# A decoder-layer kernel on one core: four projection units on unscaled x, and another order of the projection's units

### Which function is being tuned?

```python
zp = rms_norm(x_prompt, norm1) @ w_in
oa_p, wkv_p, shift_p = rwkv_branch(zp[..., :RW_IN], ...)
q_p, kvc_p, kvs_p, kvw_p, gates_p = nsa_inputs(zp, q_norm, ks_norm, kw_norm)
...
zs = rms_norm(x_sample, norm1) @ w_in
```

### What was edited?

The scale per token (1/rms) is taken out of the first four channel units: they multiply the weights by xg = x * gain, and VectorE multiplies by 1/rms when it empties their PSUM. VectorE adds the eight chunks of squares, so that the matrix of ones is applied once (2 matmuls in place of 16), behind unit 0. hT is made from xg later. Unit order: 4 channel units, 15 token units, 10 channel units. On the sync queue the 30 KB of parameters come first, then x, the first 128 columns of slab 0, the rest of it, and the constants (with the ones) behind those; before, the constants led.

```diff
--- before.py
+++ after.py
@@ -149,6 +149,7 @@
         par = io["par_sb"]
         xT = t("p1_xT", [P, KC, T])
         sq = t("p1_sq", [P, KC, T])
+        xg = t("p1_xg", [P, KC, T])
         rstd = t("p1_rstd", [P, T])
         hT = scr[:, 0:KC * T].rearrange("p (c t) -> p c t", c=KC)
         wgate = scr[:, KC * T:KC * T + 2 * D].rearrange("p (b c n) -> p b c n", b=2, c=KC)
@@ -161,11 +162,11 @@
         gains = t("p1_gains", [P, 3, HD])
         gate = t("p1_gate", [P, NEV, 24])
 
-        slabs = [("T", 512), ("T", 512), ("T", 512), ("T", 160), ("q", 512), ("kvcs", 512), ("kvwg", 280)]
+        slabs = [("T", 512, 0), ("q", 512, 4), ("kvcs", 512, 5), ("kvwg", 280, 6), ("T", 512, 1), ("T", 512, 2), ("T", 160, 3)]
         units = []
-        for s, (kind, width) in enumerate(slabs):
+        for s, (kind, width, src) in enumerate(slabs):
             if kind == "T" and width == 512:
-                units += [(s, "T", 128 * j, 128, 4 * s + j) for j in range(4)]
+                units += [(s, "T", 128 * j, 128, 4 * src + j) for j in range(4)]
             elif kind == "T":
                 units += [(s, "T", 0, 64, 12), (s, "T", 64, 96, 13)]
             else:
@@ -179,47 +180,64 @@
 
             return len(quarters[tok_units[k][1]]) if tok_units[k][2] == 4 else n_stores[tok_units[k][1]]
 
-        nT = len(units) - len(tok_units)
+        FIRST = 4
+        nK = len(tok_units)
         last_of_slab = [max(i for i, u in enumerate(units) if u[0] == s) for s in range(len(slabs))]
 
         wgate_in, gate0 = sem("p1_wgate_in"), sem("p1_gate0")
+        gains_in = sem("p1_gains_in")
         cst_in, const_in, x_in = sem("p1_cst_in"), sem("p1_const_in"), [sem("p1_x_in0"), sem("p1_x_in1")]
         w_ready = [sem(f"p1_w_ready{i}") for i in range(NW)]
         squared, sumsq, h_ready = sem("p1_squared"), sem("p1_sumsq"), sem("p1_h_ready")
         mm_done, evac_act, evac_dve = sem("p1_mm_done"), sem("p1_evac_act"), sem("p1_evac_dve")
         normed, stored = sem("p1_normed"), [sem(f"p1_stored{i}") for i in range(NEV)]
-        h_stored = sem("p1_h_stored")
+        h_stored, w_first = sem("p1_h_stored"), sem("p1_w_first")
+        xg_ready, summed = sem("p1_xg_ready"), sem("p1_summed")
         root_in, root_out = sem("p1_root_in"), sem("p1_root_out")
         dchain, zeroed, gated = sem("p1_dchain"), sem("p1_zeroed"), sem("p1_gated")
 
+        def nth(i):
+
+            return units[i][4] if units[i][1] == "T" else i - FIRST
+
+        def on_act(i):
+
+            return units[i][1] != "T" or (units[i][4] >= FIRST and units[i][4] % 2 == 0)
+
+        def evacs(i):
+
+            return sum(1 for j in range(i + 1) if on_act(j) == on_act(i))
+
         def unit_psum(i):
             u = units[i]
+            k = nth(i)
             if u[1] == "T":
-                return in_halves(PS[0:u[3], (i % 2) * 1024:(i % 2) * 1024 + 1024])
-            k = i - nT
+                return in_halves(PS[0:u[3], (k % 2) * 1024:(k % 2) * 1024 + 1024])
             return PS[0:u[3], 2048 + (k % 2) * 512:2048 + (k % 2) * 512 + u[4]]
 
         def quarter_psum(i):
-            k = i - nT
+            k = nth(i)
             return PS[:, 2048 + (k % 2) * 512:2048 + (k % 2) * 512 + P]
 
         with nc.Block() as block:
             @block.sync
             def _(sp):
-                sp.dma_start(cst[:], io["consts"][:, 0:NCST]).then_inc(cst_in, 16)
+                sp.dma_start(par[:], io["par"]).then_inc(const_in, 16)
                 for i in range(2):
                     cs = slice(i * KC // 2, (i + 1) * KC // 2)
                     sp.dma_start(xT[:, cs], io["xT"][:, cs]).then_inc(x_in[i], 16)
-                sp.dma_start(par[:], io["par"]).then_inc(const_in, 16)
-                sp.dma_start(gains[:], io["gains"]).then_inc(const_in, 16)
-                for s in range(len(slabs)):
+                sp.dma_start(w[:, 0, :, 0:P], io["w_in"][0][:, :, 0:P]).then_inc(w_first, 16)
+                sp.dma_start(w[:, 0, :, P:512], io["w_in"][0][:, :, P:512]).then_inc(w_ready[0], 16)
+                sp.dma_start(cst[:], io["consts"][:, 0:NCST]).then_inc(cst_in, 16)
+                sp.dma_start(gains[:], io["gains"]).then_inc(gains_in, 16)
+                for s in range(1, len(slabs)):
                     if s == 3:
                         sp.wait_ge(h_ready, KC)
                         sp.dma_start(io["h_dram"], hT).then_inc(h_stored, 16)
                     if s >= NW:
                         sp.wait_ge(mm_done, last_of_slab[s - NW] + 1)
-                    wd = slabs[s][1]
-                    sp.dma_start(w[:, s % NW, :, 0:wd], io["w_in"][s]).then_inc(w_ready[s % NW], 16)
+                    kind, wd, src = slabs[s]
+                    sp.dma_start(w[:, s % NW, :, 0:wd], io["w_in"][src]).then_inc(w_ready[s % NW], 16)
                 for u in range(2):
                     sp.dma_start(wgate[:, u], io["w_gates"][u, 0]).then_inc(wgate_in, 16)
                 sp.wait_ge(h_stored, 16)
@@ -272,32 +290,30 @@
 
             @block.tensor
             def _(pe):
-                pe.wait_ge(cst_in, 16)
-                for c in range(KC):
-                    pe.wait_ge(squared, c + 1)
-                    o = slice(c * 128, c * 128 + 128)
-                    nc.tensor.matmul(PS[:, 3072:3584], cst["ones"], sq[:, c, 0:512], start=(c == 0), stop=(c == KC - 1))
-                    last = nc.tensor.matmul(PS[:, 3584:3584 + TSM], cst["ones"], sq[:, c, 512:T],
-                                            start=(c == 0), stop=(c == KC - 1))
-                last.then_inc(sumsq, 1)
                 for i, (s, kind, a, m, b) in enumerate(units):
-                    if i == 0 or units[i - 1][0] != s:
+                    if i == 0:
+                        pe.wait_ge(w_first, 16)
+                    elif i == 1:
+                        pe.wait_ge(w_ready[0], 16)
+                    elif units[i - 1][0] != s:
                         pe.wait_ge(w_ready[s % NW], 16 * (s // NW + 1))
                     out = unit_psum(i)
+                    k = nth(i)
+                    if k >= 2:
+                        before = next(j for j in range(len(units)) if (units[j][1] == "T") == (kind == "T") and nth(j) == k - 2)
+                        pe.wait_ge(evac_act if on_act(before) else evac_dve, evacs(before))
                     if kind == "T":
-                        if i >= 2:
-                            pe.wait_ge(evac_act if i % 2 == 0 else evac_dve, i // 2)
+                        src = xg if k < FIRST else hT
                         for n in range(2):
                             for c in range(KC):
-                                if i == 0 and n == 0:
-                                    pe.wait_ge(h_ready, c + 1)
-                                last = nc.tensor.matmul(out[:, n], w[:, s % NW, c, a:a + m], hT[:, c, n * TH:n * TH + TH],
+                                if n == 0 and k == 0:
+                                    pe.wait_ge(xg_ready, c + 1)
+                                last = nc.tensor.matmul(out[:, n], w[:, s % NW, c, a:a + m], src[:, c, n * TH:n * TH + TH],
                                                         start=(c == 0), stop=(c == KC - 1))
                     else:
-                        k = i - nT
-                        if k >= 2:
-                            pe.wait_ge(evac_act, nT // 2 + k - 1)
                         for c in range(KC):
+                            if k == 0:
+                                pe.wait_ge(h_ready, c + 1)
                             if a == 4:
                                 for j, (at, wd) in enumerate(quarters[kind]):
                                     last = nc.tensor.matmul(quarter_psum(i)[TSM * j:TSM * j + TSM, 0:wd], hT[:, c, TPR:T],
@@ -306,6 +322,12 @@
                                 last = nc.tensor.matmul(out, hT[:, c, a * P:a * P + m], w[:, s % NW, c, 0:b],
                                                         start=(c == 0), stop=(c == KC - 1))
                     last.then_inc(mm_done, 1)
+                    if i == 0:
+                        pe.wait_ge(cst_in, 16)
+                        pe.wait_ge(summed, 1)
+                        nc.tensor.matmul(PS[:, 3072:3584], cst["ones"], sq[:, 0, 0:512], start=True, stop=True)
+                        nc.tensor.matmul(PS[:, 3584:3584 + TSM], cst["ones"], sq[:, 0, 512:T],
+                                         start=True, stop=True).then_inc(sumsq, 1)
                 pe.wait_ge(wgate_in, 32)
                 pe.wait_ge(root_in, 1)
                 for n in range(2):
@@ -330,11 +352,11 @@
                 act.wait_ge(zeroed, 1)
                 for i, (s, kind, a, m, b) in enumerate(units):
                     if kind == "T":
-                        if i % 2 == 0:
+                        if on_act(i):
                             act.wait_ge(mm_done, i + 1)
                             nc.scalar.activation(two(z[0:m, b, 0:T]), unit_psum(i), ACT.Copy).then_inc(evac_act, 1)
```

(44 more changed lines are left out.)

### What did one profiled run look like?

One profiled execution on the slowest core, in us unless ns is written; L12 is line 12 of the kernel. 1 busy time (PEld: TensorE's weight loads), 2 busy tenths in 40 slices (PEclk: granted clock), 3 DMA queues, 4 the chain that ended last, 5 costly groups with the idle time before them and its releaser, 6 DMA issues. The chain is left out here.

```text
span 1546.5 us, 26243 instructions
## 1 busy us (share of the span) xinstructions
PE 1253.2 (81%) x10532; PEld 769.8 (50%) x10532; DVE 505.6 (33%) x1085; ACT 273.1 (18%) x561; POOL 185.6 (12%) x230
## 2 busy tenths in 40 slices
PE   5999989989996387577558999959888887888882
PEld 3885466779994255433236775523333332333330
DVE  2001337925656354466244214411311011011113
ACT  2000144302211122355111002211101011011110
POOL 0000120200000350034220100011101111001100
PEclk9999999999999599699778999979989998899997
DMA  7013112250000680634384862189999999999984
GB/s 317 22 55 118 36 58 70 84 139 8 5 4 32 214 255 13 178 96 161 94 290 146 337 247 113 59 320 377 397 408 412 407 413 402 414 411 404 413 369 183
DMA packets 90922, 327.88 MB, mean 212 GB/s; under 512 B 25049, under 2 KB 59018, under 8 KB 76378
## 3 DMA queue, kind: packets, MB, share of 16 engines
q1 hardware_dynamic: 71338, 293.42, 49.4%
q0 software_dynamic: 10800, 24.12, 4.8%
q10 hardware_dynamic: 8672, 8.74, 1.7%
HBM read 309.44 MB, written 28.85 MB: 219 GB/s over the span
## 5 line engine op out<-in xcount | busy, mean ns | idle before, releaser
L2722 DVE TENSOR_TENSOR e_g<-e_g,PS 64x512 f32<-64x512 f32 x32 | 22.1, 690 | 312.0 <-ACT e_g L2684 312.0
L294 PE MATMUL PS<-scr,p_w 128*128 128x272 f32 (+2 forms) x448 | 105.7, 399 | 6.1 <-DVE scr L369 6.1
L2619 PE MATMUL PS<-big,e_xs 128*64 128x512 f32 x352 | 85.5, 642 | 23.7 <-DMA big<-in_w_exp_up 23.0
L2619 PE MATMUL PS<-first,e_xs 128*64 128x512 f32 x352 | 86.4, 648 | 21.5 <-DMA first<-in_w_exp_up 20.8
L294 PEld LDWEIGHTS PS<-scr,p_w 128*128 128x128 f32 (+2 forms) x448 | 84.0, 188 | 27.4 <-issue 6.9
L2619 PE MATMUL PS<-second,e_xs 128*64 128x512 f32 x320 | 77.9, 643 | 19.2 <-DMA second<-in_w_exp_up 19.2
L907 PE MATMUL PS<-scr 128*128 128x272 f32 x352 | 85.7, 407 | 8.0 <-PEq L2848 5.7
L907 PEld LDWEIGHTS PS<-scr 128*128 128x128 f32 x352 | 69.3, 198 | 23.7 <-issue 8.8
L2558 POOL DMA_INDIRECT xe<-scratch_h_dram,toks x32 | 30.0, 937 | 358.5 <-PE PS L2609 273.4
L306 PE MATMUL PS<-p_w,scr 128*128 128x512 f32 (+1 forms) x192 | 70.7, 529 | 0.0
L2684 ACT ACTIVATE e_g<-PS 64x512 f32<-64x512 f32 x32 | 18.9, 591 | 291.8 <-PE PS L2619 291.8
(11 more groups left out here) (557 smaller groups left out, 2015.6 us busy)
## 6 DMA issues: line engine op xcount, KB each, us to landing
first<-in_w_exp_gate SPq DMA_DIRECT2D x11, 2048.0 KB
first<-in_w_exp_up SPq DMA_DIRECT2D x11, 2048.0 KB
first<-in_w_exp_down SPq DMA_DIRECT2D x11, 2048.0 KB, 24.4
big<-in_w_exp_gate SPq DMA_DIRECT2D x11, 2048.0 KB, 29.0
big<-in_w_exp_up SPq DMA_DIRECT2D x11, 2048.0 KB, 33.4
big<-in_w_exp_down SPq DMA_DIRECT2D x11, 2048.0 KB, 25.4
second<-in_w_exp_up SPq DMA_DIRECT2D x10, 2048.0 KB, 33.2
second<-in_w_exp_gate SPq DMA_DIRECT2D x10, 2048.0 KB, 28.8
```

Source lines behind the costliest of these rows:

```text
L294: last = nc.tensor.matmul(out[:, n], w[:, s % NW, c, a:a + m], hT[:, c, n * TH:n * TH + TH], start=(c == 0), stop=(c == KC - 1))
L2619: last = M(ps, xs[:, b, c, :], w[s][m][:, c * DE:c * DE + DE], start=(c == 0), stop=(c == KC - 1))
L2722: V.tensor_tensor(g[:, b, :], g[:, b, :], psU, ALU.mult).then_inc(h_out, 1)
```

### What were the times without the change?

| what | before |
|---|---|
| time, median of 3 runs (lowest to highest) | 1544.06 us (1543.41 to 1549.11) |
| the profiled execution's own time; its span | 1548.55 us; 1546.5 us |
| PE busy in the span | 1253.2 us (81%) |
| DVE, ACT busy in the span | 505.6 us (33%), 273.1 us (18%) |
| PE busy, from 0 to 11 us | 0.02 of 11.00 us |
| PE busy and granted clock, 11 to 28.5 us | 11.44 of 17.50 us, 0.95 |
| PE busy and granted clock, 28.5 to 47 us | 18.50 of 18.50 us, 0.87 |
| PE busy, each stretch from 47 to 207 us | all of it, clock 1.00 |
| PE and ACT busy, 195 to 207 us (last token units) | 12.00 and 9.36 of 12.00 us |
| PE busy, 215 to 222 us | 2.75 of 7.00 us |

### What was predicted before the run?

TensorE was taken to limit the projection stage once it starts, without a pause from 28.50 to 217.75 us. A gain of 16 us at the start and 3 us at the end sum to 19 us: 1525 us, range 1519 to 1532.

### Faster or slower?

Change in run time: -1.0%.

The changed kernel took 1531.2 us (median of 4 runs, 1528.22 to 1532.28) against 1544.32 us (median of 4, 1543.41 to 1549.11) of the kernel before. The ratio is 0.9897 with a 95% interval of 0.9871 to 0.9923: 1.0% faster, between 0.8% and 1.3%. The two medians lie 13.1 us apart; the ratio times 1544 us gives 15.9 us; the two profiled spans, 1546.5 and 1528.5 us, differ by 18.0 us. The times of one kernel lie up to 5.7 us apart, so neither of the first two is exact; of the 18.0 us, 3.3 us come from a part of the program that is the same in both kernels, as is shown further down. 1525 us was forecast, within 1519 to 1532.

The account below looks back on a forecast made before the run.

Parts of the forecast that it names:

- The start: First channel matmul of the projection stage at 11 us, 17.5 us earlier; gain 16 us.
- the norm chain would be hidden: Squares, root and reciprocal move behind units 0 and 1: 1/rms near 28 us, hT near 36 us, before token units near 44.
- The slow clock of the first microseconds: The slow clock at TensorE's start is paid in either version.
- The ones matmuls: Matmuls with the matrix of ones inside TensorE's projection block, said to cost about 1.3 us.
- the token units between keep their own eviction pace: Mid projection stage: token units keep their eviction pace; a channel unit of over 7 us absorbs ScalarE's backlog after the last.
- way to end slower: Token units wait for ScalarE and VectorE, some 1.5 us in each of 15, plus stalled unit 2: 1553 us; slower 0.02.
- The end: Projection stage's end: with channel units last only the barrier is left, about 2.7 us instead of 5.71; gain 3 us.
- the following stage shifts as a whole: The stage after the projection was said to move earlier as a whole; no separate size given.

### Why was the prediction right, and where it missed?

The forecast was 1525 us (1519 to 1532), as the sum of a start 17.5 us earlier, less 1.3 us for the matmuls with the matrix of ones, and 3 us at the end of the projection stage. Measured were 1531.2 us against 1544.32 us, a ratio of 0.9897 (0.9871 to 0.9923).

**Main cause: TensorE starts on the projection at 11.26 us in place of 28.50 us.** TensorE limits that stage, so its start carries through. With the new start alone and the units in their old order, the kernel had a ratio of 0.9912 (0.9874 to 0.9951) to the kernel before, as much as the whole change within the intervals; with the new order of units alone the ratio was 1.0007 (0.9980 to 1.0035), nothing. At a mark some 110 us into the next stage, the load of the recurrent state, the first came 15.8 us earlier than before, the second 1.05 us later, and the whole change 14.7 us earlier. Of the 17.2 us, 3.4 us come from sending x ahead of 1517 KB of constants (with the constants put back at the head of the queue the first matmul started at 14.68 us) and 13.8 us from the rest: units that need no norm, with their first 128 columns of weights sent ahead of the slab. What that split is worth by itself was not run; some 3.8 us by an estimate from the pace of x.

**The start, forecast at 11 us: right.** So was the claim that the norm chain would be hidden: it still ends near 27 us, and TensorE pauses for it nowhere. The slow clock of the first microseconds was paid as before: the first unit took 10.0 us where the three behind it took 22.25 us together. The ones matmuls held TensorE for 1.0 us, not 1.3; a slow phase at the start that was 0.3 us longer makes up the rest.

**That the token units between keep their own eviction pace: this step failed, by 2.5 us.** The new order puts a 2048 KB weight load beside the last stores of keys and values. They landed in 7.2 us, not 2.0 us, ScalarE waited for the buffer and TensorE 2.51 us for ScalarE. With that load issued later, the stores landed in 2.0 us, the wait was gone and the next stage started at 203.22 us in place of 205.43 us. The forecast had named such waits in its way to end slower, 1.5 us in each of 15 units; one unit in 15 had it.

**The end, forecast as 3 us with 2.7 us left for the barrier: the mechanism was right, the size low.** The 2.7 us were an estimate from no row. The pause at the barrier fell from 5.71 to 1.10 us, a gain of 4.6 us, and was 6.36 us with the new start and the old order. Start, ones matmuls with the longer slow phase, wait and end add up to 17.2 - 1.3 - 2.5 + 4.6 = 18.0 us, and that is how much earlier the next stage starts (205.43 in place of 223.46 us).

**That the following stage shifts as a whole: this step failed, and it is why less than 18 us was left.** TensorE's clock had its slow phase behind the 5.7 us pause, on the next stage's first merge-gate unit (16 matmuls), which has slack. With that pause gone the slow phase came behind the next pause, 5.2 us long, on two gate units that the low-rank matmuls wait for: 17.9 us for both in place of 14.9 us. Of 18.0 us, 14.4 us reached the first sigmoid on those results, and 14.7 us the load of the recurrent state, which is issued some 110 us into that stage. The 3.6 us between 18.0 and 14.4 are 2.9 us of slow clock (the sigmoid now comes 3.0 us behind the end of VectorE's work, 0.1 us before) and 0.7 us by which VectorE's first load landed later in the stage. With the pause filled by 11 matmuls whose result nothing reads, the clock stayed at 1.00, the two units took 14.95 us, and the sigmoid came 2.4 us earlier in the stage, though VectorE had started 0.6 us later. So the better end of the projection stage, 4.6 us, was taken back by 2.5 us of waiting and 2.9 us of slow clock, both brought by the same reordering of the units; that is why the order alone changed nothing (in its own trace a pause 4.6 us shorter, against waits of 2.42 and 1.14 us and two gate units 1.4 us longer). The load's 0.7 us is no part of that: it is there with the new start in either order, and its cause stays open.

**That the time came inside the range is in part luck.** The two failed steps took 2.5 us and (18.0 less 14.7) 3.3 us that the sum did not have. The end of the stage gave 1.6 us more than the sum had, since the barrier was estimated too long, and that covered part of them.

**The rest.** 14.7 us, read at that load, is what the change delivers into the unchanged part of the program, and it lies between the 13.1 us by which the medians differ and the 15.9 us that the ratio makes of 1544 us. The 18.0 us between the two profiled spans is not the better measure: 3.3 us of it come from behind that load, where both programs are the same. Over seven traces, one for each kernel, that part took 1205.7 to 1217.4 us. What makes it vary as a whole was not settled.

### What carries over to other kernels?

Where a matrix engine waits for a norm, give it work that the norm commutes with, and apply the scale as PSUM is emptied; and let the queue bring the operands of the first matmul before constants that are used later. Before a reordering is credited with a shorter pause, look for the next pause behind it: here the slow phase of the clock came there instead, on units that have no slack. A new order of work is also a new order of transfers, so look at which small stores now run beside a large load, and at who waits for their buffers.

### What did the runs show of the hardware?

A 128 KB store took 7.2 us from issue to landing beside a 2048 KB load, and 2.0 us with that load moved away. At the start of the next stage, a pause of TensorE of 4.7 to 6.4 us was followed by work at a reduced granted clock in each of the six kernels that had one (32 records in 9.81 and 10.18 us in place of 7.57 us; 64 in 16.29 to 17.93 us in place of 14.90 us). The clock had fallen inside the pause each time (in the changed kernel it stood at 0.50 over the last 0.7 us). With the pause cut to 0.7 us by filler matmuls there was no slow phase behind it. In the kernel with the constants first, a wait of 2.4 us at the token units was followed by a granted clock of 0.76 over the next 7 us, while the wait at the same place in the changed kernel (2.5 us) and in the one with the filler matmuls (3.1 us) left it at 1.00; so a short wait sometimes costs more than its length.
